# Shifting one tile of matmul operands by 96 floats: the high parts of the normed activations in the feed-forward

**Trace summary.** How to read it: one execution, slowest core, us unless ns; L and a number is a source line. 1 busy time by engine, 2 the same in 40 slices (tenths; PEclk the granted TensorE clock), 3 DMA queues, 4 the chain that set the end, 5 groups by cost and what they waited for, 6 DMA issues and landing times.

```text
span 2161.2 us, 34292 instructions
## 1 busy us (share of the span) xinstructions
PE 2107.6 (98%) x14218; PEld 1860.8 (86%) x14218; DVE 1658.2 (77%) x2986; ACT 1049.4 (49%) x1714; POOL 109.2 (5%) x86
## 2 busy tenths in 40 slices
PE   5999999999999999999999999999999999999999
PEld 4999889988878878888888888888988889999999
DVE  5988979888588777667874899885469877776984
ACT  3457635675333554542223555451344547545673
POOL 0000000000000321210000000000000313000000
PEclk9999999999999999999999999999999999999999
DMA  9874577545331111135552455535453212664553
GB/s 344 270 247 156 182 235 249 157 141 175 98 78 59 59 59 40 40 107 175 186 175 97 137 195 195 195 132 187 132 137 98 79 59 79 195 215 157 181 181 127
DMA packets 280812, 324.69 MB, mean 150 GB/s; under 512 B 28496, under 2 KB 261456, under 8 KB 280528
## 3 DMA queue, kind: packets, MB, share of 16 engines
q1 hardware_dynamic: 280656, 322.50, 46.1%
HBM read 321.42 MB, written 1.05 MB: 149 GB/s over the span
## 4 chain that ended last, share of the span: by engine, by line
PE 85%; DVE 12%; ACT 1%; DMA 1%; issue 0%; SPq 0%; DVEq 0%; ACTq 0%
PE ps L796 83%; DVE arena L2689 1%; DVE parts L2248 1%; DVE ring L2201 1%; DVE parts L2657 1%; DVE arena L2348 1%; PE ps L1340 1%; DVE parts L2471 1%; DMA ring<-w_in 1%; DVE arena L2868 0%; DMA ring<-w_ada_t 0%; DVE ada_dot L2201 0%; ACT hT L1804 0%; DVE arena L2818 0%; DVE arena L2706 0%
## 5 line engine op out<-in xcount | busy, mean ns | idle before, releaser
L796 PE MATMUL ps<-parts,w_high 128*128 128x256 f32 (+1 forms) x6776 | 1155.3, 320 | 3.2 <-DVE parts L3007 0.9
L796 PEld LDWEIGHTS ps<-parts,w_high 128*128 128x128 f32 x6776 | 986.3, 188 | 113.7 <-issue 13.3
L796 PE MATMUL ps<-parts,parts 128*128 128x256 f32 (+1 forms) x3772 | 649.6, 314 | 10.5 <-DVE parts L2471 4.6
L796 PEld LDWEIGHTS ps<-parts,parts 128*128 128x128 f32 x3772 | 545.2, 188 | 62.1 <-DVE parts L2471 6.0
L1605 ACT ACTIVATE w_high<-ring 128x1024 fp32r<-128x1024 f32 (+2 forms) x452 | 450.9, 1014 | 227.2 <-PE ps L796 146.6
L2657 DVE TENSOR_TENSOR parts<-ring,w_high 128x1024 fp32r<-128x1024 f32 (+2 forms) x292 | 334.0, 1150 | 111.9 <-ACT w_high L1605 111.8
L2201 DVE CUSTOM_DVE_ANT_0 ring<-ring,c_rows,cols 128x1024 f32<-128x1024 f32 x144 | 182.8, 1278 | 26.6 <-DMA ring<-ada_w_t 11.5
L2147 POOL TENSOR_TENSOR parts<-ring,w_high 128x512 fp32r<-128x512 f32 x80 | 108.8, 1385 | 1726.0 <-ACT w_high L1605 1726.0
L2689 DVE SCALAR_TENSOR_TENSOR arena<-arena,cols 128x512 f32<-128x512 f32 (+1 forms) x240 | 159.4, 664 | 6.3
L796 PE MATMUL ps<-arena 128*128 128x257 f32 (+6 forms) x800 | 138.1, 389 | 1.7 <-DVE arena L2797 1.1
L796 PEld LDWEIGHTS ps<-arena 128*128 128x128 f32 (+2 forms) x800 | 94.3, 166 | 33.5 <-issue 13.1
(11 more groups left out here) (274 smaller groups left out, 1729.0 us busy)
## 6 DMA issues: line engine op xcount, KB each, us to landing
ring<-w_in SPq DMA_DIRECT2D x118, 1024.0 KB, 5.3
ring<-ada_w_t SPq DMA_DIRECT2D x48, 1024.0 KB, 4.9
ring<-ffn_w_up SPq DMA_DIRECT2D x44, 1024.0 KB, 5.5
ring<-w_ada_t SPq DMA_DIRECT2D x24, 1024.0 KB, 6.9
ring<-w_out SPq DMA_DIRECT2D x16, 1024.0 KB, 5.2
ring<-ffn_w_down SPq DMA_DIRECT2D x16, 1024.0 KB, 5.3
ring<-w_out SPq DMA_DIRECT2D x16, 512.0 KB, 4.5
ring<-w_mlstm_out SPq DMA_DIRECT2D x8, 1024.0 KB, 5.4
```

Of the source, the lines that this page charges most:

```text
L796: return tensor.matmul(o, a, b, start=first, stop=last)
```

**Old kernel.**

| | before |
|---|---|
| median of 3 runs | 2161.15 us |
| the profiled execution: its own time, its span | 2163.05 us, 2161.2 us |
| TensorE matmul (PE) busy | 2107.6 us, 98% |
| TensorE weight load (PEld) busy | 1860.8 us, 86% |
| VectorE (DVE) busy | 1658.2 us, 77% |
| ScalarE (ACT) busy | 1049.4 us, 49% |
| chain that ended last | PE 85%, DVE 12%, ACT 1%, DMA 1% |
| mean granted TensorE clock | 0.996 |

**Task.**

```python
def conv_ffn(h, w_up, dw_w, dw_b, w_down):
    u = dwconv(h @ w_up, dw_w, dw_b)          # w_up: 1024 x 5632, conv over 3 positions
    a, g = jnp.split(u, 2, axis=-1)
    return (a * jax.nn.silu(g)) @ w_down      # w_down: 2816 x 1024
...
    x = x + g1 * mix_x
    hx = rmsnorm(x, norm2_w[l]) * (1.0 + sc2) + sh2
    x = x + g2 * conv_ffn(hx, ffn_w_up[l], ffn_conv_w[l], ffn_conv_b[l], ffn_w_down[l])
    if want_ctx:                              # layer 0 only
        xc = xc + g1c * mix_c
        hc = rmsnorm(xc, norm2_w[l]) * (1.0 + sc2c) + sh2c
        xc = xc + g2c * conv_ffn(hc, ffn_w_up[l], ffn_conv_w[l], ffn_conv_b[l], ffn_w_down[l])
```

**Change tried.** The tile's start in the arena goes from 19584 to 19680 (96 floats, 384 bytes), and FREE_HIGH moves with it. The arena itself starts 128 bytes past a multiple of 1 KB. So in layer 0 a row of the "up" high parts, 512 columns with 2 KB from row to row, started 640 bytes past a multiple of 1 KB and now starts at one. In layer 1 the tile had its own address, 208 floats lower, of which the second half of each row (columns 256 to 511) is read: those reads started 832 bytes past a multiple of 1 KB. That separate address is gone; layer 1 uses layer 0's, and its reads start at a multiple of 1 KB. The first six down tiles move from 640 to 0 bytes in layer 0 and from 832 to 192 in layer 1. No instruction is added or removed, and the low parts, the weights and all other tiles stay where they are.

```diff
-        MV_AT, PB_AT, FREE_AT = 12544, 20864, 19584
+        MV_AT, PB_AT, FREE_AT = 12544, 20864, 19680
...
         BACK = CTX - ASIDE
-        h_high_late = {"mix": under([P, KT, TT], MV_AT + ASIDE), "gate": under([P, KT, TT], PB_AT - BACK), "up": under([P, KT, TT], FREE_AT - BACK)}
-        FREE_HIGH, ODD_PADS, ODD_COLUMNS, EVEN_PADS, EVEN_COLUMNS = 23680, 13440, 17536, 11264, 15488
+        h_high_late = {"mix": under([P, KT, TT], MV_AT + ASIDE), "gate": under([P, KT, TT], PB_AT - BACK)}
+        FREE_HIGH, ODD_PADS, ODD_COLUMNS, EVEN_PADS, EVEN_COLUMNS = 23776, 13440, 17536, 11264, 15488
...
-        assert Ff.at == FREE_AT and FREE_AT + KT * TT <= N_ARENA
+        assert Ff.at <= FREE_AT and FREE_AT + KT * TT <= N_ARENA
```

**Predicted.** TensorE was taken to bound the kernel where the change acts, its strips following without an idle gap. From 2161.15 us, 3.9 (layer 1) and 1.7 (layer 0) were subtracted: about 2155.5 us, range 2145 to 2165.

**After the run.** The kernel needs nearly the same time, 0.23% more.

| | before | after |
|---|---|---|
| median | 2161.15 us | 2165.53 us (9 runs, 2164.38 to 2169.61) |
| span of the profiled execution | 2161.2 us | 2164.5 us |
| PE busy | 2107.6 us | 2110.0 us |

The nine runs of the kernel before that were made beside them have a median of 2161.15 us too (2157.22 to 2163.42). The ratio is 1.0023 with a 95% interval of 1.0013 to 1.0032: slower, by 4.4 us between the medians.

What follows compares the result with a forecast made beforehand.

Steps and rivals of the forecast that it cites:

- Nothing is added or removed, so only the pace can alter: Up-projections of both layers: only matmuls reading the moved tile can change pace, 16 of each strip's 24, 42 strips per layer.
- In layer 0 no row shows an excess, but a row that starts on a boundary may cross one fewer: Layer 0's up-projection: 10 ns less per matmul reading the tile would give 6.7 us; a quarter counted, 1.7 us.
- The 0.10 us per strip of layer 1 over the normal pace comes mostly from the tile's place: Layer 1's up-projection: the moved tile causes most of the excess; all of it over 42 strips would be 4.3 us.
- the normal pace: 113.5 ns for a 256-column matmul, taken from layer 1's down-projection (114 ns) and half of layer 0's 227 ns.
- The rival that was named: Layer 1: starts at multiples of 1 KB clash with weight loads, 7 ns for each of 672 matmuls, about 2166 us; slower 0.16.
- The six moved down tiles are too few to matter: Down-projections: moving six down tiles was given no term in the sum.

**Why the prediction was wrong.**

**The outcome and its main cause.** The kernel became 4.4 us slower (2161.15 to 2165.53 us, ratio 1.0023, interval 1.0013 to 1.0032); 2155.5 us, faster, had been forecast, with a range of 2145 to 2165 that missed it by half a microsecond. The cause is layer 0's up-projection: with its tile of high activations at a multiple of 1 KB, while the weights start 128 bytes past one, a strip of 24 matmuls (8 of high weight by high activation, 8 low by high, 8 high by low) takes 5.56 us instead of 5.44, and 42 strips lose 4.7 us. With that tile moved alone the stage lost the same (4.54 us over 40 strips) and the kernel took 1.0036 of before (interval 1.0023 to 1.0048); moving it 128 bytes further, to the same start as the weights, took the loss away (0.02 us). What counts is the distance between the starts of the matmul's activations and of its weights, modulo 512 bytes: with only the high weights moved by 128 bytes on top, the matmuls of high weight by high activation in that stage came back to 227 ns in mid-group, and those of other stages that had been at 227 went to 233. Why the distance counts stays open.

**Nothing is added or removed, so only the pace can alter.** Right. PE was busy for all of 180 us of that stage before and after, at the same granted clock, and did 780 matmuls instead of 795.

**In layer 0 no row shows an excess, but a row that starts on a boundary may cross one fewer: counted as -1.7 us.** This is the main step that failed. The rows of before said only that 640 and 128 bytes run alike, 227 ns for 512 columns. The gain at 0 was a guess about blocks of memory, and no row had a start at 0 in it. It came out as +4.7 us, 7.0 ns more for each of the 672 matmuls, where 10 ns less, counted at a quarter, had been put down. Nor is a multiple of 1 KB special: with the tile at 512 bytes past one the stage lost the same 4.54 us.

**The 0.10 us per strip of layer 1 over the normal pace comes mostly from the tile's place: counted as -3.9 us.** Wrong as well. Its up-projection won 0.25 us, its down-projection lost 0.3, and with layer 1's part alone the kernel took 2160.01 us against 2159.01 (ratio 1.0006, interval 0.9997 to 1.0015). The old address did not force the excess: in a kernel where layer 1 was as before and only layer 0's tile was moved (to 512 bytes past a multiple of 1 KB), the same stage ran at 113.3 ns from its first strip on, and the trace of before has that pace for a strip near the stage's begin. Those rows were there to be read; a stage was taken to have one pace because a few strips in its middle had. The down-projection of layer 1, from which the normal pace was taken, does not run at it throughout either. The timeline of PE before, with the line that follows the group counted:

```profile
2144.84 2.03 PE L796 MATMUL ps<-parts,w_high 128*128 128x256 f32 x16
2146.71 1.07 PE L796 MATMUL ps<-parts,parts 128*128 128x256 f32 x8
```

After its first strips its groups of low weight by high activation, the kind counted, take 113.3 ns, but the sixteen matmuls with high weights between them take 1.87 us, 117 ns each. What the address can do here stays open: layer 1's reads of this tile started 192 bytes above the weights before and 128 below them after (modulo 512), and the same start was never tried.

**The rival that was named** was that starts at multiples of 1 KB clash with the weight loads, at 7 ns for each of 672 matmuls, ending at about 2166 us. A clash with the weights' place was the right kind, and 7 ns was the right size, but the layer was wrong and so was the condition: a multiple of 1 KB is slow only against weights that start elsewhere. It was put in layer 1, with 0.16 for slower in all; that layer 0 happens to have 672 such matmuls too makes its 2166 us agree with 2165.53, and that is luck. The trace held a hint for it that was left unused: in layer 1's mixers, where activations start at 320 and weights at 128, matmuls of 512 columns took 233.4 ns, against 227 in layer 0, where both start at 128.

**The six moved down tiles are too few to matter.** Right in size: the down-projections were 0.2 us longer in layer 0 and 0.3 us in layer 1.

**What to carry to other kernels.**

When fp32r matmuls follow one another without a gap, tabulate the pace from start to start by the place of both operands, moving and stationary, before an address is called good or bad. Here 512-column matmuls ran at 226.7 ns with both starting at the same place modulo 512 bytes and at 232 to 233 with 128 bytes between them. Move one tile alone and in steps: a round number has no merit of its own. And look at the head of a stage as well as its middle, since the pace can change within it without any change of address. Two traces of one kernel can also differ by a stage's pace or by the granted clock, so compare stage by stage before a difference of a few microseconds is put down to the change.

**What the runs showed of the hardware that was not expected.**

- The distance between the starts of the matmul's moving operand and of its weights, modulo 512 bytes, changes the pace of fp32r matmuls by about 3%: for 512 columns 226.7 ns at a distance of 0, and 232 to 233 ns with the activations 128 bytes below the weights, 128 above or 192 above; 320 above gave 230.1 to 230.8 ns. The Trainium skill, "SBUF — State Buffer", section "Who interferes with whom", gives TensorE two SBUF read ports, one for the moving operand and one for the weight load, and calls them independent. These runs do not fit that: moving the weight buffers alone by 128 bytes made layer 0's mixers slower, 227.0 to 232.9 ns.
- The penalty is not constant from one matmul to the next: in layer 0's up-projection of the changed kernel the starts alternate between 229 and 237 to 238 ns apart, and after a switch to a well placed operand three or four matmuls (232, 232, 231 ns) pass before 227 is reached.
- Matmuls of 256 columns showed two steady paces with identical addresses, 113.3 and 117.8 ns, over a whole stage: 4.2 us over 40 strips of layer 1's up-projection, and 1.6 us in a projection of the first block. The unchanged kernel's runs spread from 2151.73 to 2161.18 us in one set of nine, with mean granted clocks of 0.997 to 1.0; how much of that spread the two paces make and how much the clock was not shown.
